# Moving the x operand 128 bytes on in SBUF, and everything behind it by 512

### What does this kernel compute?

```python
def hybrid_layer(x, mem, norm_g, mem_norm_g, w_in, w_mem_kv, w_pool, pool_scale, w_out):
    B, S, _ = x.shape
    h = rmsnorm(x, norm_g)
    z = h @ w_in
    q_a, k_a, v_a, g_a, u_p, g_p, q_m, g_m = jnp.split(z, IN_OFFSETS, axis=-1)
    ...
    y_a = y_a.reshape(B, S, MOBA_WIDTH) * jax.nn.silu(g_a)
    y_p = multiscale_pool(u_p, w_pool, pool_scale) * jax.nn.silu(g_p)
    mem_h = rmsnorm(mem, mem_norm_g)
    mk, mv = jnp.split(mem_h @ w_mem_kv, 2, axis=-1)
    ...
    y = jnp.concatenate([y_a, y_p, y_m], axis=-1) @ w_out
    return x + y
```

### Which lines change?

A filler of 32 floats (128 bytes a partition) is allocated ahead of `xT` and given back together with it, so that only `xT` starts 128 bytes later; `f567` and `w_end`, which take the same place, start where they did. `xT` then ends 128 bytes behind `w_end`, and a second filler of 128 floats (512 bytes) keeps `mem_raw` and all that follows clear of it: those tensors start 512 bytes later than before. No instruction, size, wait or order is changed.

```diff
         early = ExitStack()
+        sb("ahead_of_xT", [P, 32], F32, early)
         xT = sb("xT", [P, KT, 2, S], F32R, early)
         early.close()
         early = ExitStack()
...
         w_end = sb("w_end", [P, SPLIT, 2, TPP, COLS], F32R)
+        sb("past_xT", [P, 128])
         early = ExitStack()
         mem_raw = sb("mem_raw", [P, KT + KT * S], F32, early)
```

### Where does the old version spend its time?

The page is one execution under the profiler, slowest core; times in us unless marked ns, Lnnn a source line. Parts: engine busy times, 40 slices in busy tenths (PEclk is TensorE's granted clock), DMA queues, the critical chain, the costliest instruction groups (busy, mean ns, idle before and its releaser), DMA issues.

```text
span 428.9 us, 5922 instructions
## 1 busy us (share of the span) xinstructions
PE 420.0 (98%) x2244; PEld 362.4 (84%) x2244; DVE 303.6 (71%) x330; ACT 241.2 (56%) x325; POOL 39.4 (9%) x64
## 2 busy tenths in 40 slices
PE   9999999999999999999999999999999999999993
PEld 8888888888888888888889888888899888888882
DVE  4876865366787699856565689797667488897852
ACT  6864784384263766464465443755565566765611
POOL 1000000000050000000000230502000211000160
PEclk9999999999999999999999999999999999999998
DMA  8999969999979738746336354564646999468023
GB/s 280 414 415 420 404 199 371 119 302 330 161 182 270 255 97 314 234 141 196 100 116 228 98 189 151 165 216 169 241 148 190 249 411 301 175 242 294 4 87 109
DMA packets 28252, 96.34 MB, mean 225 GB/s; under 512 B 3777, under 2 KB 4289, under 8 KB 27329
## 3 DMA queue, kind: packets, MB, share of 16 engines
q1 hardware_dynamic: 24624, 83.26, 57.8%
q10 hardware_dynamic: 2448, 8.52, 5.5%
q0 software_dynamic: 1152, 4.19, 5.3%
HBM read 93.87 MB, written 2.10 MB: 224 GB/s over the span
## 4 chain that ended last, share of the span: by engine, by line
PE 90%; DVE 5%; issue 3%; ACT 1%; POOL 0%; DVEq 0%; POOLq 0%; ACTq 0%
PE ps L623 32%; PE ps L626 16%; PE ps L639 4%; PE ps L641 4%; PE ps L640 4%; PE ps L680 3%; PE ps L682 3%; PE ps L681 3%; PE ps L663 3%; PE ps L665 3%; PE ps L664 3%; PE ps L604 3%; DVE w_lo L1099 2%; PE ps L611 1%; PE ps L762 1%
## 5 line engine op out<-in xcount | busy, mean ns | idle before, releaser
L1099 DVE TENSOR_TENSOR w_lo<-w_raw,w_hi 128x1024 fp32r<-128x1024 f32 x133 | 165.6, 1263 | 72.8 <-ACT w_hi L864 72.2
L623 PE MATMUL ps<-xT,w_hi 128*128 128x512 f32 x640 | 202.2, 397 | 0.4 <-DVE w_lo L1099 0.4
L864 ACT ACTIVATE w_hi<-w_raw 128x1024 fp32r<-128x1024 f32 x133 | 137.9, 1055 | 82.3 <-PE ps L626 52.8
L626 PEld LDWEIGHTS ps<-xT,w_lo 128*128 128x128 f32 x640 | 120.3, 188 | 28.3
L626 PE MATMUL ps<-xT,w_lo 128*128 128x256 f32 x640 | 125.9, 278 | 0.0
L623 PEld LDWEIGHTS ps<-xT,w_hi 128*128 128x128 f32 x640 | 97.8, 189 | 0.9 <-DVE w_lo L1099 0.6
L567 POOL TENSOR_TENSOR gate<-gate,att 128x1024 f32<-128x1024 f32 x4 | 9.6, 2406 | 149.5 <-ACT part_b L1041 149.5
L976 ACT ACTIVATE part_b<-ps 128x1024 f32<-128x1024 f32 x11 | 11.3, 1025 | 18.2 <-PE ps L626 18.2
L640 PE MATMUL ps<-w_lo,yT 128*128 128x512 f32 x46 | 17.9, 390 | 0.0
L639 PE MATMUL ps<-w_hi,yT 128*128 128x512 f32 x46 | 17.9, 390 | 0.0
L641 PE MATMUL ps<-w_hi,yT 128*128 128x512 f32 x46 | 17.9, 389 | 0.0
(11 more groups left out here) (207 smaller groups left out, 621.7 us busy)
## 6 DMA issues: line engine op xcount, KB each, us to landing
w_raw<-in_w_in SPq DMA_DIRECT2D x94, 512.0 KB, 4.6
w_raw<-in_w_out SPq DMA_DIRECT2D x30, 512.0 KB, 4.8
w_raw<-in_w_mem_kv SPq DMA_DIRECT2D x13, 512.0 KB, 12.2
x_t_raw<-in_x_t SPq DMA_DIRECT2D x8, 256.0 KB, 12.9
rows<-in_x ACTq DMA_DIRECT2D x2, 1024.0 KB, 10.1
rows<-in_mem ACTq DMA_DIRECT2D x2, 1024.0 KB, 11.0
x_f<-in_w_in SPq DMA_DIRECT2D x4, 512.0 KB, 7.0
x_f<-in_w_in POOLq DMA_DIRECT2D x4, 512.0 KB, 10.8
```

The lines of the kernel that those rows point to most:

```text
L623: pe.matmul(ps[:, bank0(g) + f, :], hi[:, t, f * P:(f + 1) * P], moving[:, kt], start=(kt == 0), stop=(kt == KT - 1), skip_group_check=True)
L626: m = pe.matmul(ps[:, bank0(g) + f, 0:S], lo[:, t, f * P:(f + 1) * P], moving[:, kt, 0], start=False, stop=(kt == KT - 1), skip_group_chec ...
L864: act.activation(halves_of(n)[0], whole_of(n), ACT.Copy).then_inc(hi_done, 1)
L1099: dve.tensor_tensor(lo, whole_of(n), hi.bitcast(F32), ALU.subtract).then_inc(lo_done, 1)
```

### What were the times without the change?

| what | us |
|---|---|
| median of 3 runs (430.58 to 432.95) | 431.48 |
| the profiled execution, its own time | 430.73 |
| its span in the trace | 428.9 |
| TensorE busy (98% of the span) | 420.0 |
| weight loads busy (84%, they overlap the matmuls) | 362.4 |
| VectorE busy (71%) | 303.6 |
| ScalarE busy (56%) | 241.2 |

### What happened to the run time?

Run time stayed within half a per cent, up by 0.35%.

The changed kernel took 432.92 us as the median of 22 runs (431.49 to 433.96), the kernel before 431.25 us beside it: a ratio of 1.0035, with a 95% interval of 1.0025 to 1.0045. It is slower by about 1.5 us by this ratio (1.7 us between the two medians). The profiled execution took 431.56 us.

The account below looks back on a forecast made before the run. TensorE was taken to bound the kernel, busy for 420.0 of 428.9 us. 320 groups times 0.697 us is 223 us before and after, the rest is untouched, so 431.4 us, range 428.6 to 434.2 us.

Parts of the forecast that it names:

- What bounds the kernel: Where the change acts, TensorE is the bound: busy for 420.0 of 428.9 us, matmuls with xT following without a gap.
- the fixed cost of changing weights, not a matter of place: Each matmul, whether xT moves or is loaded, carries about 14 ns over its columns, read as the cost of changing weights.
- the rest: Everything outside the 320 groups with xT moving (223 us before and after), taken as untouched by the change.
- A second support of that step: Weight loads last 186 to 193 ns throughout, shorter than the 0.226 us between matmul starts with the weights moving.
- The 18 us that an undone clash might give back: If 128 bytes undid a clash in 1280 matmuls with xT moving: 18 us back, near 413 us; little weight.
- The strongest way to the other side: Moving xT off the 512-byte grid reads worse: 5.5 us over 320 groups, 437 us; chance 0.16 of slower by over 0.5%.

### Why was the prediction wrong?

The prediction was no change: 431.4 us, with 428.6 to 434.2 us as its range. The time lies inside that range, but the kernel became slower, clear of the noise (432.92 us against 431.25, ratio 1.0025 to 1.0045).

**What bounds the kernel: right.** TensorE is the bound, and no other engine enters. Moving all tensors behind x by 512 bytes without moving x left the kernel at 431.15 us against 430.90, within its interval.

**The step that failed: the excess over the columns is "the fixed cost of changing weights, not a matter of place".** A matmul took some 14 ns more than its columns need, and the prediction put this down to the change of weights, wherever the tensors start in a partition. So its sum left "the rest" untouched, the two value groups among it, in which 128 by 128 pieces of x are loaded into TensorE and 512 columns of weights move past them. It was argued from the pace being alike in all pairings of slices. But all of these operands stood on the same 512-byte grid, so the trace of before held no pairing at another distance and could not show what distance does. The runs show that place matters. With x 128 bytes from the weights' place, the matmuls that load it went from 388 to 390 ns to 390 to 404 ns, and from 226.7 to 232.6 ns between starts. In both traces taken of the changed kernel 0.9 us was lost between 139 and 197 us, 0.8 us of it at these 132 matmuls, and no other stage lost as much as 0.1 us.

A second support of that step mixed two stages. The loads of 186 to 193 ns were called shorter than the 0.226 us between starts, but they are the loads beside a moving x. There four of them (some 0.75 us) belong to a group that takes 0.697 us, so beside a moving x the loads are not the shorter part.

**That the time stayed within 0.5% was luck.** Few matmuls load x. The same 128 bytes between the weights and all that is loaded took the kernel to 435.09 us, 0.9% more.

**The main cause is the place of the loaded operand against that of the moving weights, not its place as such.** With x, weights and all else 128 bytes on together, x is off the grid as in the change, and the kernel took 430.96 us against 430.90. With the weights alone 128 bytes on and x on the grid, it took 435.09 us: the stages that load an activation paid 3.3 us. Another 0.64 us went near 6 us in its trace, where TensorE's full clock began at 7.07 us instead of 5.76; that moment also varies between executions in which nothing of this stage moved. With only the output's operand 128 bytes on, it took 432.89 us, and the loss stood in the output stage alone (84.2 us instead of 82.4). With that operand 256 bytes on it took 430.78 us, with 389 ns matmuls.

**The 18 us that an undone clash might give back: rightly given little weight.** 128 bytes gave nothing back: a group with x moving took 0.697 us as before, and a loaded operand 128 bytes off took more. The old place is the better of the distances tried, with 389 ns at 0 and 256 bytes. Whether the 13 to 14 ns that remain there are a fixed cost is not shown.

**The strongest way to the other side: right in direction, wrong in operand and size.** It was that a moving operand off the 512-byte grid reads worse, for 5.5 us. The stage where x moves kept its pace, 4.18 us for six groups before and after. It was the loaded x that cost, in the shorter stage, and the trace accounts for 0.9 us of it. The measured difference was 1.5 us in one measurement and 0.9 us in another. The fastest runs differ by 0.9 and 0.8 us; why the others scatter higher in the first measurement stays open.

### What carries over to other kernels?

When TensorE is the bound and each matmul loads a new tile while float32r columns of another tensor move, start the two tensors at the same byte modulo 256 in a partition. Here 128 bytes apart cost some 6 ns of 227 per matmul, 256 bytes cost nothing, and shifting both together cost nothing. Other distances were not tried. A filler that puts one tensor right can put another pair wrong, so list for each stage which operand is loaded and which moves before a tensor is shifted.

### What did the runs show of the hardware?

- The pace of a matmul of 512 float32r columns depends on where the loaded operand stands against the moving one. The Trainium skill, in "TensorE: Matmul & The Clock Gate", section "Step-by-step: what each phase is for", describes two independent read ports for the two operands and a time of N cycles alone. By that, place would change nothing; the measurement decides otherwise, with 226.7 ns between starts on one grid and 232.6 ns with xT 128 bytes off, at a granted clock of 1.00 in that stretch of both traces.
- The weight loads show a little of it. Of the 132 loads of xT none lasted 192 ns before and 20 did after; all others lasted 187 or 188 ns. Each of the 20 is the load for the matmul that follows one of 404 ns, so a long load and a long matmul stand side by side. With yT 128 bytes off it is 46 of its 330 loads, where it was 8. One line of these loads, before and after:

```profile
L680 PEld LDWEIGHTS ps<-w_hi,xT x32: 187/188/188, 144.5 to 179.1; 128*128 128x128 f32 x32
L682 PEld LDWEIGHTS ps<-w_hi,xT x32: 187/188/192, 144.5 to 179.9; 128*128 128x128 f32 x32
```

- The two stages are not alike. With x moving and the weights loaded, 128 bytes took 4 ns from the high matmuls' recorded length and put 2 ns onto the low ones', and left the pace at 0.697 us a group. Of the 1280 weight loads there, 143 lasted 192 ns before and 15 after. That stage also mixes matmuls of 512 and 256 columns, so whether the role or the mix makes the difference was not tried.
- TensorE's full clock does not begin at the same time in every execution: the records of eight traces have it begin between 4.65 and 7.07 us, during matmuls that follow one another from 1.0 us on. Where it begins while the 128-column matmuls at the start still run, their starts go from 213 ns apart to 112.
